# Two networks in sequence on one core: other byte offsets for the matmuls' operands

## Chip, core and metric

The kernel runs on one core of a Trainium2 chip. The metric is the device time of one execution, in microseconds (us). Times before the change are the median of three runs.

## What is computed

The reference chains two small networks on 256 tokens of 1024 features, all in fp32. The first has two layers, each with a projection `x @ w_in`, three kinds of attention (decayed softmax, stick-breaking, sparse), gates, an output projection, a layer norm, a feed-forward part (`square(relu(x @ w_ff_in)) @ w_ff_out`) and a second norm. The second network has two layers as well, on the 256 tokens and on 256 context tokens beside them:

```
x = x + 0.5 * m2 * swiglu(modulate(rms_norm(x), m0, m1), ffn_w_in[l, 0], ffn_w_out[l, 0])
x = x + m5 * mixer(modulate(rms_norm(x), m3, m4))        # layer 0: MLA, layer 1: sliding window
x = x + 0.5 * m8 * swiglu(modulate(rms_norm(x), m6, m7), ffn_w_in[l, 1], ffn_w_out[l, 1])
```

with `swiglu(h) = (silu(h @ w_g) * (h @ w_u)) @ w_out` and a hidden width of 2816. The context goes through the same steps up to the second mixer, so three of the four feed-forward units work on 512 columns (tokens and context) and the last one on 256.

## The kernel before

**Weights.** All weight matrices come from HBM in chunks of up to 2048 fp32 values per partition, into a ring of three slots `raw` (SyncE issues the transfers). For each chunk ScalarE writes `w_hi`, the chunk rounded to fp32r (`prep`, L913), and VectorE the remainder `w_lo = raw - w_hi` (L1217). The activations are split the same way into `_hi` and `_lo`.

**Products.** `product` (from L1964) issues three matmuls into one accumulator: hi by hi, hi weights by lo activations, lo weights by hi activations. Each has its own weight load. `tile` (from L1970) runs them over the k-tiles of the contraction. The weights are the stationary operand, 128 x 128; the activations are the moving one, with 256 or 512 columns of 4 bytes in each partition. The call that issues every matmul is `mm` (L1937), so all matmuls stand under that line.

**Stages.** The first block (the first network) works on 256 columns: projections and gates from `x_hi`/`x_lo`, the output projection from `m_hi`/`m_lo`, the second half of its feed-forward part from `f_hi`/`f_lo`. Then follow the feed-forward unit (0, 0), the first mixer, the units (0, 1) and (1, 0), the second mixer and the unit (1, 1). A unit (L1698 on VectorE, L2274 on TensorE) makes two passes. In a pass TensorE multiplies the modulated input `h` with 22 weight tiles over 8 k-tiles, and then the gated product `un` with 8 weight tiles over 11 k-tiles. With three matmuls per product that is 2 x 22 x 8 x 3 = 1056 matmuls on `h` and 2 x 8 x 11 x 3 = 528 on `un` in a unit. The order within a pass is written out in the code and the same before and after.

**Addresses.** Tiles are placed by hand. `fixed` (L543) lays tiles out one after the other from `base`, which is a multiple of 32: the slots `raw`, `w_hi`, `w_lo` first, each 8192 bytes per partition. Every weight tile used as an operand begins at a multiple of 512 bytes within its slot, so all of them have the same address modulo 512, that of `base`. The work region `work` begins after three small ring tiles (`t1`, `t2`, `t3`) whose start is moved up to a given address modulo 512:

```
top[0] += (base + PHASE1_OFFSET - top[0]) % BANK_SPAN
```

`at` (L593) places a tile at a number of KiB from `work`. So `x`, `f`, `m` and the operands of both mixers (`h`, `cq`, `ckv`, `om`, `ow`) all lie 192 bytes (`PHASE1_OFFSET`) from the weights, modulo 512; their k-tiles follow at 1024 or 2048 bytes. The operands of the units have places of their own in the table `UNIT_OFFSETS`, `(h, un)` for each unit, and are moved within the region to reach them:

```
h_by, un_by = ((off - PHASE1_OFFSET) % BANK_SPAN / 1024 for off in (h_off, un_off))
```

Of the kernel before, what the change touches and what calls it, by code (L numbers as in the profile page):

```python
# [166 lines left out]


BANK_SPAN = 512
PHASE1_OFFSET = 192  # L170
UNIT_OFFSETS = {(0, 0): (0, 64), (0, 1): (128, 256), (1, 0): (448, 320), (1, 1): (64, 0)}
SPLIT_TILES = (HT - 2, HT - 1)
FFN_CHUNKS = HT + len(SPLIT_TILES) + KT
assert FFN_CHUNKS % SLOTS == 0
# [357 lines left out]
def build(nc, dram, out, per_pass, measured):  # L532

    ctx = ExitStack()
    with ctx:
# [7 lines left out]
        def fixed(name, shape, dt=F32):  # L543
            size = 4 * int(np.prod(shape[1:]))
            t = nc.alloc_sbuf_tensor_at(name, shape, dt, offset=top[0])
            top[0] += (size + 31) // 32 * 32
            return t
# [26 lines left out]
        top8 = fixed("top8", [P, 2, 8])  # L574
        top[0] += (base + PHASE1_OFFSET - top[0]) % BANK_SPAN
        ring_at = top[0]
# [16 lines left out]
        def at(name, kib, shape, dt=F32):  # L593
            t = nc.alloc_sbuf_tensor_at(name, shape, dt, offset=work + int(kib * 1024))
            assert kib * 1024 + 4 * int(np.prod(shape[1:])) <= 94 * 1024, name
            return t
# [34 lines left out]
        h_of, un_of = {}, {}  # L631
        for (l, which), (h_off, un_off) in UNIT_OFFSETS.items():
            h_by, un_by = ((off - PHASE1_OFFSET) % BANK_SPAN / 1024 for off in (h_off, un_off))
            h_of[l, 2 * which] = [at(f"h_{z}{l}{which}", k + h_by, [P, KT, 2 * S], F32R) for z, k in (("hi", 0), ("lo", 16))]
# [1932 lines left out]
```

How the kernel before makes its waits and increments, by code:

```python
        @block.sync  # L722
# [4 lines left out]
            def slot_free():  # L727
                kind, k = RING_ORDER[n[0] - SLOTS] if n[0] >= SLOTS else ("main", n[0] - SLOTS)
                if kind == "main":
                    sp.wait_ge(lo_made, c.value(lo_made, k + 1 + SLOTS))
                else:
                    sp.wait_ge(mod_full, c.value(mod_full, k + 2))
# [31 lines left out]
            sp.dma_start(rows_d[0:4, :], dram["mla_q_norm_2"][0].rearrange("(t p) -> t p", p=P)).then_inc(rows_in, 16)  # L764
            sp.dma_start(rows_d[4:6, :], dram["mla_kv_norm_2"][0].rearrange("(t p) -> t p", p=P)).then_inc(rows_in, 16)
            sp.dma_start(rows_d[6:14, :], dram["c_2"][0].rearrange("(t p) -> t p", p=P)).then_inc(rows_in, 16)
            sp.dma_start(rows_d[14:22, :], dram["c_ctx_2"].rearrange("(t p) -> t p", p=P)).then_inc(rows_in, 16)
            sp.dma_start(phase[:, :], dram["constants"][:, N_FIXED:N_FIXED + N_PHASE]).then_inc(phase_in, 16)
            sp.wait_ge(raw_set, c.value(raw_set, 1))
            for i in c.passes("layers", LAYERS):
# [14 lines left out]
                def modulation(j):  # L786
                    sp.wait_ge(mod_full, c.value(mod_full, j + 1))
                    layer, step, first = MOD_GROUPS1[j // MOD_GROUP]
                    cols = bass.ds(i * (256 * step) + 256 * (first + j % MOD_GROUP), 256)
                    sp.dma_start(mod_slot, dram["mod_w_2"][layer][:, cols].rearrange("(k p) n -> p k n", p=P)
                                 ).then_inc(mod_in, c.did(mod_in, 16))
```

## Time and profile before

| | |
|---|---|
| median of three runs | 3013.84 us (3009.72 to 3018.47) |
| the profiled execution's own time | 3018.59 us |
| its span, first to last instruction | 3016.8 us |
| mean granted TensorE clock | 0.956 |
| matmuls, and as many weight loads | 17184 |
| moved by DMA | 394.47 MB |

A profile lists instructions with their engine, source line, tiles and duration. Matmuls are pipelined: one begins while the one before it drains, so a matmul's duration is longer than the time from its start to the next one's. PE stands for TensorE, PEld for its weight loads, DVE for VectorE, ACT for ScalarE. The chain is the work that ended last, followed back step by step to what released it.

### The profile page before, as it was taken

How to read it: one execution, taken by the hardware profiler on the slowest of the kernel's cores; microseconds unless marked ns; L12 is line 12 of the kernel's file. 1: busy time of each engine (PE TensorE's matmuls, PEld its weight loads, DVE VectorE, ACT ScalarE, POOL GpSimd, SP SyncE). 2: the span in 40 equal slices, each digit the busy share in tenths (PEclk: the TensorE clock that was granted, in tenths of full speed). 3: DMA queues.
4: the chain of work that ended last, by engine and by line, in shares of the span. 5: the costliest groups of instructions: out<-in, count | busy, mean ns of one | idle time of the engine just before them, and what ended most of it. 6: DMA issues, size and time to landing. Idle time of an engine off the chain costs nothing.

```text
span 3016.8 us, 45005 instructions
## 1 busy us (share of the span) xinstructions
PE 2797.9 (93%) x17184; PEld 2373.4 (79%) x17184; DVE 1561.1 (52%) x2274; ACT 1095.7 (36%) x1415; POOL 0.2 (0%) x4
## 2 busy tenths in 40 slices
PE   7899899989989969999979989999989999889897
PEld 7788799878779967777756667777777777767897
DVE  5676565667556563333464553333443333566555
ACT  3353453435345343232231432222232322335543
POOL 0000000000000000000000000000000000000000
PEclk9998999999899989999988999999999999989998
DMA  8445567554456734444422014434423445211463
GB/s 234 149 158 164 182 196 206 162 166 155 153 184 191 198 105 119 113 125 127 127 68 70 1 56 119 136 102 132 140 84 107 124 121 150 86 56 43 135 180 104
DMA packets 585234, 394.47 MB, mean 131 GB/s; under 512 B 43686, under 2 KB 579140, under 8 KB 584900
## 3 DMA queue, kind: packets, MB, share of 16 engines
q1 hardware_dynamic: 585028, 391.63, 44.7%
q8 instruction: 141, 2.31, 0.3%
q14 instruction: 65, 0.53, 0.1%
HBM read 390.54 MB, written 1.05 MB: 130 GB/s over the span
## 4 chain that ended last, share of the span: by engine, by line
PE 82%; DVE 9%; ACT 3%; issue 3%; DMA 2%; DVEq 0%; SPq 0%; ACTq 0%
PE bank L1937 82%; DVE w_lo L1217 3%; ACT w_hi L913 2%; DMA raw<-in_ffn_w_out 2%; DVE xs L1232 1%; DVE t L1232 1%; DVE t L1225 1%; DVE h_lo L1232 0%; ACT t L917 0%; DVE qk L1225 0%; DMA raw<-in_w_in 0%; DVE acc L1225 0%; DVE t L1229 0%; ACT h_hi L917 0%; DVE rings L1232 0%
## 5 line engine op out<-in xcount | busy, mean ns | idle before, releaser
L1217 DVE TENSOR_TENSOR w_lo<-raw,w_hi 128x2048 fp32r<-128x2048 f32 (+3 forms) x338 | 689.9, 2041 | 636.0 <-ACT w_hi L913 633.5
L913 ACT CAST w_hi<-raw 128x2048 fp32r<-128x2048 f32 (+3 forms) x338 | 574.8, 1701 | 829.1 <-PE bank L1937 404.9
L1937 PE MATMUL bank<-h_hi,w_hi 128*128 128x512 f32 (+1 forms) x1560 | 576.9, 370 | 52.5 <-DVE h_lo L1232 41.4
L1937 PE MATMUL bank<-h_lo,w_hi 128*128 128x512 f32 (+1 forms) x1560 | 572.2, 367 | 0.0
L1937 PE MATMUL bank<-h_hi,w_lo 128*128 128x512 f32 (+1 forms) x1560 | 571.4, 366 | 0.0
L1937 PE MATMUL bank<-x_hi,w_hi 128*128 128x256 f32 x1344 | 385.4, 287 | 30.3 <-DVE x_lo L1232 13.2
L1937 PEld LDWEIGHTS bank<-h_hi,w_hi 128*128 128x128 f32 x1560 | 298.1, 191 | 118.6 <-issue 58.4
L1937 PE MATMUL bank<-x_lo,w_hi 128*128 128x256 f32 x1344 | 378.1, 281 | 0.0
L1937 PE MATMUL bank<-x_hi,w_lo 128*128 128x256 f32 x1344 | 377.9, 281 | 0.0
L1937 PEld LDWEIGHTS bank<-h_hi,w_lo 128*128 128x128 f32 x1560 | 297.7, 191 | 50.3
L1937 PEld LDWEIGHTS bank<-h_lo,w_hi 128*128 128x128 f32 x1560 | 297.7, 191 | 50.0 <-issue 1.5
L1937 PEld LDWEIGHTS bank<-x_hi,w_hi 128*128 128x128 f32 x1344 | 257.4, 192 | 39.2 <-DVE x_lo L1232 15.4
L1937 PE MATMUL bank<-un_hi,w_hi 128*128 128x512 f32 (+1 forms) x704 | 257.9, 366 | 8.9 <-DVE xs L1232 8.3
L1937 PEld LDWEIGHTS bank<-x_lo,w_hi 128*128 128x128 f32 x1344 | 257.5, 192 | 0.0
L1937 PEld LDWEIGHTS bank<-x_hi,w_lo 128*128 128x128 f32 x1344 | 256.8, 191 | 0.0
L1937 PE MATMUL bank<-un_lo,w_hi 128*128 128x512 f32 (+1 forms) x704 | 256.5, 364 | 0.0
L1937 PE MATMUL bank<-un_hi,w_lo 128*128 128x512 f32 (+1 forms) x704 | 256.1, 364 | 0.0
L917 ACT ACTIVATE t<-bank 128x512 f32<-128x512 f32 (+1 forms) x176 | 100.6, 572 | 304.8 <-PE bank L1937 303.0
L1225 DVE TENSOR_TENSOR t<-bank,t 128x512 f32<-128x512 f32 (+1 forms) x88 | 55.0, 625 | 225.1 <-PE bank L1937 220.2
L1937 PEld LDWEIGHTS bank<-un_hi,w_hi 128*128 128x128 f32 x704 | 132.9, 189 | 36.4 <-DVE xs L1232 15.2
L1937 PEld LDWEIGHTS bank<-un_hi,w_lo 128*128 128x128 f32 x704 | 132.9, 189 | 21.3
L1937 PEld LDWEIGHTS bank<-un_lo,w_hi 128*128 128x128 f32 x704 | 133.0, 189 | 20.6
(281 smaller groups left out, 3782.2 us busy)
## 6 DMA issues: line engine op xcount, KB each, us to landing
raw<-in_ffn_w_in SPq DMA_DIRECT2D x176, 512.0 KB
raw<-in_ffn_w_out SPq DMA_DIRECT2D x64, 704.0 KB
raw<-in_w_in SPq DMA_DIRECT2D x40, 1024.0 KB
xs<-in_mod_w SPq DMA_DIRECT2D x36, 1024.0 KB, 6.8
raw<-in_mod_w SPq DMA_DIRECT2D x36, 1024.0 KB
raw<-in_w_ff_in SPq DMA_DIRECT2D x32, 1024.0 KB
raw<-in_w_ff_out SPq DMA_DIRECT2D x32, 1024.0 KB
raw<-in_w_out SPq DMA_DIRECT2D x8, 1024.0 KB
```

What stands on the lines that cost most here:

```text
L913: act.copy(w_hi[s][:, w], raw[at % SLOTS][:, w]).then_inc(hi_made, c.did(hi_made))
L917: return act.activation(o, i, func, bias=bias, scale=scale, **kw)
L1217: dve.tensor_tensor(w_lo[s][:, w], raw[r][:, w], w_hi[s][:, w].bitcast(F32), ALU.subtract).then_inc(lo_made, c.did(lo_made))
L1225: return dve.tensor_tensor(o, a, b, op)
L1232: return dve.scalar_tensor_tensor(out=o, in0=a, scalar=s1, in1=b, op0=op0, op1=op1)
L1937: ins = pe.transpose(o, l, r) if transpose else pe.matmul(o, l, r, start=start, stop=stop)
```

## The change

The constant `PHASE1_OFFSET` goes from 192 to 224, so the work region and the three ring tiles before it move up by 32 bytes, and with them all tiles placed by `at`. The table `UNIT_OFFSETS` gets other values; a unit's `h` and `un` are placed by it, whatever the region's start. Modulo 512 the operands lie at these distances from the weights:

| operand | before | after |
|---|---|---|
| first block, both mixers | 192 | 224 |
| unit (0, 0): h, un | 0, 64 | 96, 160 |
| unit (0, 1): h, un | 128, 256 | 224, 0 |
| unit (1, 0): h, un | 448, 320 | 0, 96 |
| unit (1, 1): h, un | 64, 0 | 160, 96 |

Instructions, shapes, waits and their order stay as they are.

```diff
--- before.py
+++ after.py
@@ -167,8 +167,8 @@
 
 
 BANK_SPAN = 512
-PHASE1_OFFSET = 192
-UNIT_OFFSETS = {(0, 0): (0, 64), (0, 1): (128, 256), (1, 0): (448, 320), (1, 1): (64, 0)}
+PHASE1_OFFSET = 224
+UNIT_OFFSETS = {(0, 0): (96, 160), (0, 1): (224, 0), (1, 0): (0, 96), (1, 1): (160, 96)}
 SPLIT_TILES = (HT - 2, HT - 1)
 FFN_CHUNKS = HT + len(SPLIT_TILES) + KT
 assert FFN_CHUNKS % SLOTS == 0
```

## Rows read from the trace of the kernel before

**Rows 1.** The page: busy time of each engine, and the chain by engine.

```profile
PE 2797.9 (93%) x17184; PEld 2373.4 (79%) x17184; DVE 1561.1 (52%) x2274; ACT 1095.7 (36%) x1415; POOL 0.2 (0%) x4
...
PE 82%; DVE 9%; ACT 3%; issue 3%; DMA 2%; DVEq 0%; SPq 0%; ACTq 0%
```

**Rows 2.** The chain by line, for 0:1095, 1120:1520, 1795:2555 and 2800:3000.

```profile
by line: PE bank L1937 85.5%; issue 2.5%; DVE w_lo L1217 1.5%; DVE qk L1225 1.0%; DMA raw<-in_w_in 0.9%; ACT w_hi L913 0.8%; DVE xs L1232 0.6%; DVE rings L1232 0.5%; DVE t L1225 0.5%; ACT gates L917 0.5%; DVE raw L1271 0.5%; ACT rings L917 
...
by line: PE bank L1937 87.1%; DMA raw<-in_ffn_w_out 3.5%; issue 1.8%; DVE w_lo L1217 1.6%; ACT w_hi L913 1.4%; DVE xs L1232 1.1%; DVE t L1232 1.0%; ACT h_hi L917 0.5%; DVE h_lo L1232 0.4%; DVE t L1225 0.4%; DVE acc L1225 0.4%; ACT t L917 0.
...
by line: PE bank L1937 88.8%; DMA raw<-in_ffn_w_out 4.1%; DVE w_lo L1217 1.7%; ACT w_hi L913 1.4%; issue 1.4%; DVE xs L1232 1.0%; DVE t L1232 0.3%; SPq L740 0.3%; DVE acc L1225 0.2%; ACT t L917 0.2%; ACT h_hi L917 0.1%; DVE h_lo L1232 0.1%;
...
by line: PE bank L1937 61.6%; DVE w_lo L1217 16.1%; ACT w_hi L913 13.3%; DVE xs L1232 4.0%; issue 3.2%; DVE t L1225 0.4%; DVE acc L1225 0.4%; ACTq L1089 0.3%; ACT sqt L917 0.2%; DVEq L1251 0.2%; ACTq L911 0.1%; ACT un_hi L917 0.0%; ACT t L9
```

**Rows 3.** The chain in order of time: start us, us, what (350 to 560).

```profile
362.61 185.29 PE bank L1937 x1596
```

**Rows 4.** Stretches: us, PE busy (x matmuls), granted clock, DMA share, GB/s.

```profile
908.00:923.00 15.00, 15.00 (x135) 1.00 0.44 135
926.00:946.00 20.00, 20.00 (x172) 1.00 0.78 246
950.00:970.00 20.00, 20.00 (x179) 1.00 0.63 197
972.00:998.00 26.00, 26.00 (x223) 1.00 0.69 196
1001.00:1081.00 80.00, 80.00 (x682) 1.00 0.76 212
1220.00:1250.00 30.00, 30.00 (x134) 1.00 0.55 159
1294.00:1314.00 20.00, 20.00 (x89) 1.00 0.44 127
1891.00:1921.00 30.00, 30.00 (x131) 1.00 0.56 160
1967.00:1987.00 20.00, 20.00 (x90) 1.00 0.39 114
2293.00:2323.00 30.00, 30.00 (x130) 1.00 0.55 160
2369.00:2389.00 20.00, 20.00 (x89) 1.00 0.38 112
1537.00:1562.00 25.00, 25.00 (x109) 1.00 0.49 115
...
2806.00:2862.00 56.00, 56.00 (x478) 1.00 0.53 148
2866.00:2894.00 28.00, 28.00 (x236) 1.00 0.79 221
```

**Rows 5.** Groups by form: line, engine, tiles, shape, count | busy, mean ns | idle.

```profile
L1937 PE MATMUL bank<-h_hi,w_hi 128*128 128x512 f32 x1144 | 458.2, 401 | 44.6 <-DVE h_lo L1232 36.8 <-DVE xs L1232 2.8 <-DVE kd L1235 2.0
...
L1937 PE MATMUL bank<-un_hi,w_hi 128*128 128x512 f32 x528 | 208.1, 394 | 8.9 <-DVE xs L1232 8.3
...
L1937 PE MATMUL bank<-x_hi,w_hi 128*128 128x256 f32 x1344 | 385.4, 287 | 30.3 <-DVE x_lo L1232 13.2 <-DVE cond_st L1225 12.0 <-ACT rings L917 5.0
...
L1937 PE MATMUL bank<-f_hi,w_hi 128*128 128x256 f32 x512 | 143.9, 281 | 0.0
...
L1937 PE MATMUL bank<-m_hi,w_hi 128*128 128x256 f32 x128 | 37.4, 292 | 0.4 <-DVE mods L1225 0.4
...
L1937 PE MATMUL bank<-om_hi,w_hi 128*128 128x512 f32 x64 | 25.4, 397 | 1.4 <-DVE om_lo L1225 1.4
...
L1937 PE MATMUL bank<-cq_hi,w_hi 128*128 128x512 f32 x48 | 19.9, 415 | 8.1 <-DVE cq_lo L1225 7.1 <-DVE qn L1235 0.9
```

**Rows 6.** Tile h_hi, its writers: count, ns min/median/max, first and last start.

```profile
L917 ACT ACTIVATE h_hi<-t,mods x88: 492/507/513, 1122.1 to 2804.8; 128x256 fp32r<-128x256 f32 x88
L1232 DVE SCALAR_TENSOR_TENSOR h_lo<-t,mods,h_hi x88: 475/479/486, 1123.1 to 2805.4; 128x256 fp32r<-128x256 f32 x88
```

## Prediction

> **What bounds the kernel now.** I read the busy table and the chain first [rows 1]. TensorE is busy for 2797.9 of 3016.8 us, and the chain that ended last runs over its matmuls for 82% of the span; VectorE stands in it with 9%, ScalarE with 3%, DMA with 2%. Next the chain stage by stage [rows 2]: matmuls hold 85.5% of it in the first block (0 to 1095 us), 87.1% and 88.8% in the three feed-forward units of 512 columns, but only 61.6% in the last unit, of 256 columns, where the preparation of the weights (L1217, L913) has 29%. One piece alone is 1596 matmuls in 185.29 us without a break [rows 3]. So what decides the time is the distance in time from one matmul's start to the next.
>
> That distance is read from equal stretches of back-to-back matmuls [rows 4]: TensorE is busy throughout at a granted clock of 1.00 (the 2.4 GHz level), and a stretch plus one matmul's duration (0.39 us for 512 columns, 0.28 us for 256, as the means of un and f show [rows 5]), divided by the count, is the spacing. Beside each I put the byte distance of the moving operand from its weights, modulo 256, from the table of offsets in the code: the weights' columns start 512 bytes apart, so only the operand's offset is left.
>
> - 512 columns. Distance 0: 226.8 ns (30.39 us over 134; h of unit (0, 0), from 1220) and 226.6 (256 bytes; un of (0, 1), 1967). Distance 64: 229.1 twice (un of (0, 0), 1294; 320 bytes, un of (1, 0), 2369). Distance 128: 232.0 (h of (0, 1), 1891). Distance 192: 233.8 (448 bytes; h of (1, 0), 2293) and 232.9 (first mixer, 1537).
> - 256 columns. Distance 192: 113.2 and 113.3 in some stretches, 117.9, 117.8 and 117.7 in others (first block, from 908 to 1081). Distance 64: 117.7 (h of (1, 1), 2806). Distance 0: 119.8 (un of (1, 1), 2866).
>
> The same shape on the same engine thus takes up to 6.6 ns longer, by where its operand lies. Over the lowest spacing (226.7 and 113.2) the extras are 0, 2.4, 5.3 and 6.6 ns for 512 columns and 0, 4.5 and 6.6 for 256. At 2.4 GHz 6.6 ns is 16 columns, that is 64 bytes of an operand row; the values between look like that step taken in some matmuls and not in others.
>
> **The change part by part.** No instruction, transfer or wait is added, taken away or moved in its queue; only addresses change, by multiples of 32 bytes. Counts are from the groups by form [rows 5]: a 512-column unit has 1056 matmuls on h and 528 on un (3 units make 3168 of the 3 x 1144 on h and all of the 3 x 528 on un), the last unit has 1056 and 528 of 256 columns. What is saved on TensorE counts with the stage's share of the chain: 0.88 in the units, 0.855 in the first block, 0.62 in the last unit.
>
> 1. Unit (1, 0), h from 448 to 0: both distances have rows. 1056 x 6.6 ns = 7.0 us, times 0.88: -6.1 us. Unit (0, 1), un from 256 to 0: nothing.
> 2. Operands of 512 columns that go to 96, 160 or 224: un of (0, 0) and (1, 0) give back 528 x 2.4 = 1.3 us each, h of (0, 1) 1056 x 5.3 = 5.6, the mixers' 600 (88 + 64 + 48 per product, on h, om and cq), which go from 192 to 224 with the work region, 600 x 6.6 = 4.0; h of (0, 0) has nothing to give. Together 12.2, times 0.88: -10.7 us. They then pay an unknown extra e on 3768 matmuls: 3.3 us for each ns of e.
> 3. The last unit, h 64 to 160 and un 0 to 96: gives back 1056 x 4.5 + 528 x 6.6 = 8.2, times 0.62: -5.1 us; it then pays 1.0 us for each ns of an unknown extra f.
> 4. The first block, everything from 192 to 224. On x, f and m there are 3 x (1344 + 512 + 128) = 5952 matmuls. The 1536 on f pay 4.5 ns now; the others stand in either state, about half and half (of the four stretches shown from 908 two are low and two high), 2.25 on average: 6.9 + 4416 x 2.25 = 9.9, together 16.8 us, times 0.855: -14.4 us. They then pay f: 5.1 us for each ns. The few hundred on other tiles, woven into attention, are left out.
> 5. The writers. ScalarE's writes of h take 492 to 513 ns and VectorE's 475 to 486 over five different offsets [rows 6], so an offset moves them by some 10 ns at most: 176 of them, 2 us if all were on the path, and most are covered by matmuls of the tile before. I take nothing. The second mixer's 480 matmuls of 256 columns can give or take 2 us and are left out. Attention multiplies operands that both lie in the work region; their distance stays.
>
> Sum: -36.3 + 3.3 e + 6.1 f (in us, with e and f in ns).
>
> No row shows 96, 160 or 224; all seven offsets of before (0, 64, 128, 192, 256, 320, 448) are multiples of 64. Bounds from the rows: e = f = 0 gives -36 us, e = f = 6.6 gives +26 us. I take e = 2.4, the row of distance 64, and f = 2.2, the middle of the two states that distance 192, 224's neighbour, shows for 256 columns. My reason for the low end: the extra comes in steps of 64 bytes and all measured offsets are whole multiples of 64, so operand and weights always begin at the same point of such a step; half a step apart they should ask for the same piece at the same moment less often. That is an inference, not a row. Then -36.3 + 7.9 + 13.4 = -15.0 us.
>
> A rule of the Trainium skill speaks against this. By its page "SBUF — State Buffer", section "A bandwidth-pool intuition that's wrong (but worth ruling out)", TensorE has a second, independent read port for loading weights. By that rule a distance between the two reads costs nothing and the sum would be 0; the trace does not agree as far as it goes, with 226.7 against 233.4 ns for the same shape [rows 4].
>
> **Which time.** The profiled execution took 3018.59 us, its span 3016.8, the rest lies around it. It stands 4.75 us above the median of 3013.84. 3018.6 - 15.0 = 3003.6; put to the median, 2999 us.
>
> **The rivals.**
> - *The cost runs smoothly with the distance.* Then 96 pays 3.9 (between 2.4 and 5.3), 160 pays 6.0, 224 pays 3.3 at 512 columns: (1584 x 3.9 + 528 x 6.0 + 1656 x 3.3) x 0.88 = 13 us. At 256 columns 224 lies between 2.8 (today's mean) and 6.6, so 4.7: 24 us, and the last unit pays 4. Sum -36.3 + 41 = +5 us: 3019. For it: 0, 2.4, 5.3, 6.6 rise in order. Against: the fall from 6.6 at 192 to 0 at 256 is no smooth rise, and 256 columns show two states at one distance.
> - *Slower: a row that begins half a step in touches one piece more.* A 2048-byte row cut in 64-byte pieces then has 33 instead of 32, a 1024-byte row 17 instead of 16, and each matmul on 96, 160 or 224 pays the full 6.6 ns: +26 us, 3040. It decides from e = f = 3.9 on (-36.3 + 9.4 x 3.9 = 0). The first block would carry it, with 5.1 of the 9.4 us per ns. For it: the step is 64 bytes. Against: nothing in the trace begins half a step in.
> - *The distance is not the cause.* If two separate ports serve the reads, the spacings belong to the stage or the buffer, the changed offsets do nothing and the time stays at 3014. The rule of the Trainium skill named above would have it so. Against: offsets 0 and 256, 64 and 320, 192 and 448 pair up over different units [rows 4].
>
> **How the numbers follow.** Within 0.3% (9 us) is about what a measurement of this kernel can tell from no change. The forecast gets 0.50 (its own range 2977 to 3006, nearly all of it faster), the smooth curve 0.20 (mostly no change), the extra piece 0.20 (slower), the independent ports 0.10 (no change). Faster 0.48, same 0.28, slower 0.24. The low end is the floor, 3013.84 - 36.3 = 2977. Upward the range takes in both unchanged cases and the extra piece where it is half paid: 3028.
>
> **What would show it.** In the same windows: h of (1, 0) at 227 ns is certain if the distance counts; the others tell e and f directly. The forecast holds if the long stretch of the first block (1596 matmuls) takes under 184.5 us (1596 x (2.2 - 3.4) = -1.9) and h of (0, 1) comes below 230 ns. If the 512-column operands at 96 and 160 stand at 233 ns or above and that stretch takes over 189 us, the extra piece is right. Longer idle before matmuls on h, or writes of h beyond 513 ns, would mean that the writers count after all.

## The result and the profile after

The change makes the kernel slower by 0.38%: 3024.43 us (median of 17 runs) against 3012.16 us (17 runs of before beside them), ratio 1.0038, 95% interval 1.0027 to 1.0049. By the ratio that is +11.4 us, with 8 to 15 us inside the interval (the medians lie 12.3 apart; below, too, a difference in us is the ratio's). One run of e_units, at 6969 us, was slow and is left out below. The forecast was -15 us: the time lies in the range given, on the wrong side of no change.

First the page of after: busy time of each engine, then the chain by engine, as in [rows 1].

```profile
PE 2803.4 (93%) x17184; PEld 2373.6 (79%) x17184; DVE 1561.9 (52%) x2274; ACT 1095.9 (36%) x1415; POOL 0.2 (0%) x4
...
PE 83%; DVE 9%; ACT 3%; issue 3%; DMA 1%; DVEq 0%; ACTq 0%; SPq 0%
```

Counts are the same, VectorE and ScalarE differ by less than 1 us from [rows 1], and TensorE has 5.5 us more. Nothing new stands in the chain. Next the chain in order of time (start us, us, what), the two long pieces of the first block, which answer to [rows 3].

```profile
362.28 189.22 PE bank L1937 x1596
...
901.71 189.22 PE bank L1937 x1596
```

Before, the second layer's piece was:

```profile
903.07 186.91 PE bank L1937 x1596
```

The same 1596 matmuls took 185.29 us before in the first layer and 186.91 in the second; now 189.22 in both. The forecast needed less than 184.5. Then the stretches of [rows 4], at their new places (us, PE busy and matmuls, granted clock, DMA share, GB/s): two of x and one of f in the first block, then h and un of the units (0, 0), (0, 1) and (1, 0) in turn, the first mixer, and h and un of the unit (1, 1).

```profile
907.00:922.00 15.00, 15.00 (x129) 1.00 0.43 135
...
972.00:998.00 26.00, 26.00 (x222) 1.00 0.68 190
1002.00:1082.00 80.00, 80.00 (x679) 1.00 0.75 211
1223.00:1253.00 30.00, 30.00 (x130) 1.00 0.56 160
1299.00:1319.00 20.00, 20.00 (x87) 1.00 0.44 132
1900.00:1930.00 30.00, 30.00 (x130) 1.00 0.56 160
1975.00:1995.00 20.00, 20.00 (x90) 1.00 0.41 121
2298.00:2328.00 30.00, 30.00 (x134) 1.00 0.56 160
...
2374.00:2395.00 21.00, 21.00 (x92) 1.00 0.34 102
...
1546.00:1571.00 25.00, 25.00 (x109) 1.00 0.53 125
2811.00:2867.00 56.00, 56.00 (x479) 1.00 0.52 142
2871.00:2899.00 28.00, 28.00 (x236) 1.00 0.79 224
```

Read as in the prediction (stretch plus one matmul's duration, divided by the count; a count can be off by one, which is 1% where it is near 90: windows of 19.5 to 21 us around 2374 give 231.7 to 235.1 for un of (1, 0)), they give:

| distance | 512 columns, ns | 256 columns, ns |
|---|---|---|
| 0 | 226.6 (un of (0, 1)), 226.8 (h of (1, 0)) | |
| 96 | 233.8 (h of (0, 0)), 232.5 (un of (1, 0)) | 119.8 (un of (1, 1)) |
| 160 | 234.4 (un of (0, 0)) | 117.5 (h of (1, 1)) |
| 224 | 233.8 (h of (0, 1)), 232.9 (mixer) | 118.2 to 118.4 (x, f) |

The starts of single matmuls, where a whole group is taken, give 233.3 for 96 and 224, 234.2 for 160, and 118.3 for the 256 columns at 224. At 512 columns every distance that was new costs about as much as the dearest of before; at 256 columns 96 does, while 160 and 224 lie at about the higher of 192's two values (117.8). h of (1, 0), which came to 0, is the one that gained (233.8 to 226.8). The first block has lost its cheap stretches: in [rows 4] two of the four on x stand at 113.2 and 113.3, here none does. The writers of h are where they were [rows 6] (tile h_hi, its writers: ns min/median/max):

```profile
L917 ACT ACTIVATE h_hi<-t,mods x88: 492/507/513, 1123.1 to 2811.6; 128x256 fp32r<-128x256 f32 x88
L1232 DVE SCALAR_TENSOR_TENSOR h_lo<-t,mods,h_hi x88: 476/480/487, 1124.0 to 2812.1; 128x256 fp32r<-128x256 f32 x88
```

So the extra time is on TensorE's matmuls. One reading does not fit yet: the first write of h comes at 1122.1 us before and at 1123.1 after, so in these two executions the first block took only 1.0 us longer, with two long pieces that are 6.2 us longer together. The part on the clock, below, comes back to this. What was open: is it the distance, as the prediction held (theory B, below), the place of a row within a 64-byte step, as the "extra piece" rival had it (theory A), or the stage and what else runs there (theory C)?

### The profile page after: what moved, and what is told of

It reads as the page before. It is cut to its first block, busy times and chain, and to the rows that moved or that the text cites. A ratio compares the mean times of both kernels' runs of the same rounds, so it can differ in the third digit from the quotient of the medians.

```text
span 3022.7 us, 45005 instructions
## 1 busy us (share of the span) xinstructions
PE 2803.4 (93%) x17184; PEld 2373.6 (79%) x17184; DVE 1561.9 (52%) x2274; ACT 1095.9 (36%) x1415; POOL 0.2 (0%) x4
## 4 chain that ended last, share of the span: by engine, by line
PE 83%; DVE 9%; ACT 3%; issue 3%; DMA 1%; DVEq 0%; ACTq 0%; SPq 0%
PE bank L1937 83%; DVE w_lo L1217 3%; ACT w_hi L913 2%; DVE xs L1232 1%; DVE t L1232 1%; DVE t L1225 1%; DVE h_lo L1232 1%; DMA raw<-in_ffn_w_out 0%; ACT t L917 0%; DMA raw<-in_w_in 0%; DVE qk L1225 0%; DVE acc L1225 0%; DVE t L1229 0%; DVE gates L1225 0%; ACT x_hi L917 0%
```

## The experiments

**m1_map: the cost by itself.** None of the reference's computation is in it: TensorE alone multiplies constant tiles, in groups of 96 matmuls of the kernel's own pattern (hi by hi, hi by lo, lo by hi over eight k-tiles), one group for each distance in steps of 16 bytes, and all groups once more in reversed order. The edit is a TensorE program of lines like these (columns, byte offset of the weights, byte offset of the moving operand):

```
for l, r, a, z in steps(512, 0, 96): ins = pe.matmul(bank[7][:, 0:512], l, r, start=a, stop=z)
...
for l, r, a, z in steps(512, 32, 128): ins = pe.matmul(bank[4][:, 0:512], l, r, start=a, stop=z)
```

> Leaves the whole computation out: groups of 96 back-to-back matmuls (the same three products per k-tile as the kernel) at chosen addresses, one source line for each group, so that the spacing is the distance between two lines' starts over 96. Distances of 0 to 240 bytes in steps of 16, for 512 and for 256 columns, with the weights on a multiple of 512 bytes, then distances in steps of 32 with the weights 32 bytes further; then all of it once more in reverse order. Theory A (a moving row that begins in the middle of a 64-byte piece touches one piece more, wherever the weights lie): with the weights shifted by 32 the distances 0, 64, 128, 192 of 512 columns cost 233 ns or more, and 32, 96, 160, 224 there go back to 227 to 233. Theory B (only the distance between the two operands counts): the shifted groups repeat the unshifted ones within 0.5 ns, so 226.7, 229, 232.3, 233.3 at 0, 64, 128, 192 and 233 to 234 at 96, 160, 224. Theory C (the spacing belongs to the stage or to other engines' traffic, not to addresses): all groups of one width stand within 1 ns. At 256 columns A and B both expect 117 to 120 at 96, 160, 224, and 113.3 or 117.8 at 192.

The timeline of TensorE (start us, us of the group, engine, line). The first eight rows shown are 512 columns at distances 0, 32, 64, 96, 128, 160, 192 and 224, then 256 columns at 0, 192 and 224, then 512 columns with weights and moving operand both moved up by 32 bytes, at distances 0, 64, 96 and 160.

```profile
42.03 21.92 PE L60 MATMUL bank<-x,w 128*128 128x512 f32 x96
...
86.03 22.57 PE L62 MATMUL bank<-x,w 128*128 128x512 f32 x96
...
130.82 22.15 PE L64 MATMUL bank<-x,w 128*128 128x512 f32 x96
...
174.99 22.58 PE L66 MATMUL bank<-x,w 128*128 128x512 f32 x96
...
219.59 22.48 PE L68 MATMUL bank<-x,w 128*128 128x512 f32 x96
...
264.29 22.64 PE L70 MATMUL bank<-x,w 128*128 128x512 f32 x96
...
308.95 22.56 PE L72 MATMUL bank<-x,w 128*128 128x512 f32 x96
...
353.88 22.56 PE L74 MATMUL bank<-x,w 128*128 128x512 f32 x96
...
398.04 11.67 PE L76 MATMUL bank<-x,w 128*128 128x256 f32 x96
...
534.22 11.05 PE L88 MATMUL bank<-x,w 128*128 128x256 f32 x96
...
556.55 11.52 PE L90 MATMUL bank<-x,w 128*128 128x256 f32 x96
...
579.16 21.95 PE L92 MATMUL bank<-x,w 128*128 128x512 f32 x96
...
623.36 22.15 PE L94 MATMUL bank<-x,w 128*128 128x512 f32 x96
645.34 22.57 PE L95 MATMUL bank<-x,w 128*128 128x512 f32 x96
...
690.15 22.65 PE L97 MATMUL bank<-x,w 128*128 128x512 f32 x96
```

A group is 95 spacings and one duration, which is some 0.17 us longer than a spacing; so a spacing is (us - 0.17) / 96. For 512 columns: 226.6, 233.3, 229.0, 233.4, 232.4, 234.1, 233.2, 233.2 ns in the order of the distances. Distances 0, 64, 128 and 192 repeat the kernel's 226.7, 229.1, 232.0 and 232.9 to 233.8 with no other engine at work, so theory C falls. The four half-step distances cost 6.6 to 7.5 ns each: the half step that the prediction took for cheap is dear everywhere. With weights and operand both 32 bytes up, the spacings are 226.9, 229.0, 233.3 and 234.2: those of distances 0, 64, 96 and 160, although every operand row now begins elsewhere. At distance 0 a row then begins half a 64-byte step in and pays nothing; at distance 96 it begins on a whole step and pays in full. So theory A falls too: what counts is the distance between the two operands, not where a row begins. For 256 columns distance 0 is among the dearest (119.8), 192 stood at 113.3, 224 at 118.2. The reversed pass repeats the distances that the kernel uses within 1.4 ns, most of them within 0.2. It does not repeat all others: 240 bytes gave 226.7 ns in one pass and 236.6 in the other at 512 columns, and 144 bytes gave 118.7 and 113.3 at 256. So at some distances something besides the distance counts as well, and this map does not show what.

**e_first and e_units: the two parts of the change, one each.** e_first is before with the region moved alone, e_units before with the units' table alone.

```diff
-PHASE1_OFFSET = 192
+PHASE1_OFFSET = 224
```

> Only the work region moves (224 instead of 192); the units keep their offsets of before. If the first block carries the loss: x, f and m go from 116 ns on average (113.3 or 117.8) to 118.3, 5952 x 2.3 x 0.855 = +11.7 us, about 3024 (+0.39%). Rival, the units carry it: this run is within 3 us of before. Rival, a kinder clock in the first block gives the spacing back (half-rate stretches before 1070 us fell from 109 to 85 us in the two profiles): the spacing is 118.3, but the time is only 2 to 5 us over before.

```diff
-UNIT_OFFSETS = {(0, 0): (0, 64), (0, 1): (128, 256), (1, 0): (448, 320), (1, 1): (64, 0)}
+UNIT_OFFSETS = {(0, 0): (96, 160), (0, 1): (224, 0), (1, 0): (0, 96), (1, 1): (160, 96)}
```

> Only the units' table changes; the work region stays at 192. By the spacings: h of (0, 0) 1056 x 6.7 = +7.0 us, un of (0, 0) +2.7, h of (0, 1) +1.1, h of (1, 0) -6.6, un of (1, 0) +2.3, together 6.5, times 0.88: +5.7 us, about 3018 (+0.19%). If the units carry the whole loss: +12 us, 3024. If the first block carries it alone: within 2 us of before.

e_first: 3022.64 us (7 runs), ratio 1.0038 [1.0018, 1.0058] to the 3011.47 of before beside it: +11.4 us. e_units: 3016.15 us (11 runs), ratio 1.0023 [1.0008, 1.0039]: +6.9 us. The long pieces of the chain in e_first (start us, us, what):

```profile
359.69 189.21 PE bank L1937 x1596
...
899.02 189.23 PE bank L1937 x1596
```

and in e_units:

```profile
364.62 185.29 PE bank L1937 x1596
...
899.04 186.83 PE bank L1937 x1596
```

The region's move gives the first block after's 189.2 us, without the units' table; the table leaves the first block at before's times. Both parts cost time. The move by 32 bytes has the higher ratio, but the intervals of the parts (5 to 18 and 2 to 12 us) overlap. Together they would be +18.3 us; both at once measured +11.4, which the intervals allow.

**m2_width: does the collision come from the bytes of the weight load?** Again nothing of the reference is computed. If moving rows and weight rows met on the way, a weight tile of fewer columns should cost less. The second half puts one other matmul ahead of runs of 256 columns at distance 192.

```
for l, r, a, z in steps(512, 0, 0, 96): ins = pe.matmul(bank[2][0:96, 0:512], l, r, start=a, stop=z)
...
pe.matmul(bank[5][:, 0:2], w[:, 4:4 + P], x[:, 0:2], start=True, stop=True)
```

> Leaves the whole computation out: groups of 96 back-to-back matmuls again, one source line each. First part: the stationary operand is cut from 128 to 96, 64 and 32 columns, at distances 0, 64, 128, 192, 96, 224 for 512 columns and 0, 64, 192, 224 for 256. If the reads of the weight load collide with those of the moving row (theory B's mechanism), what stands above 213.3 and 106.7 ns (512 and 256 columns at 2.4 GHz) falls with the width: a quarter of the weights leaves a quarter, 226.7 to about 217 and 233.3 to 218 to 220. If the extra belongs to the moving row's own reads, the spacing does not depend on the width. Second part, for distance 192 at 256 columns, which the kernel shows at 113.3 or 117.8: before each group one matmul of 2, 64 or 256 columns whose weights begin 0, 8, 16, 24, 32 or 40 bytes further. If the state is set by where the two streams stand to each other when the run begins, the groups fall into both states by that shift, the same in both repeats; if it is chance, the repeats differ.

TensorE's timeline: 512 columns at distance 0 with weights of 128, 96, 64 and 32 columns; 256 columns at distance 0 with the same four widths; then a run of 256 columns at 192 behind a matmul of 2 columns whose weights begin 16 bytes into the tile.

```profile
41.35 21.93 PE L60 MATMUL bank<-x,w 128*128 128x512 f32 x96
63.11 22.25 PE L61 MATMUL bank<-x,w 128*96 128x512 f32 x96
85.20 22.24 PE L62 MATMUL bank<-x,w 128*64 128x512 f32 x96
107.27 22.41 PE L63 MATMUL bank<-x,w 128*32 128x512 f32 x96
...
574.45 11.66 PE L84 MATMUL bank<-x,w 128*128 128x256 f32 x96
585.95 11.30 PE L85 MATMUL bank<-x,w 128*96 128x256 f32 x96
597.08 11.05 PE L86 MATMUL bank<-x,w 128*64 128x256 f32 x96
607.97 11.04 PE L87 MATMUL bank<-x,w 128*32 128x256 f32 x96
...
774.50 11.55 PE L105 MATMUL bank<-x,w 128*128 128x256 f32 x96
```

For 512 columns at distance 0 narrower weights do not lower the spacing: 226.7, 230.0, 229.9 and 231.7 ns. With 32 columns of weights it lies between 230.5 and 239.4 ns at the six distances, far from the 217 to 220 that was expected of a collision in proportion to the weights' bytes, so that explanation found no support. The other branch, no change with the width, did not hold either (each width was run once): for 256 columns at distance 0 the spacing goes from 119.7 to 115.9, 113.3 and 113.2 ns, and for 512 columns at distance 224 from 233.2 to 229.0 (96 columns of weights), 231.6 and 239.4 (32). So the width of the weight load bears on the cost, in no simple proportion, and what happens inside stays open.

The groups of 256 columns at distance 192 behind one other matmul have means of 113.4 to 114.5 or of 117.7 to 118.7 ns (11.55 us is 118.5). The first half of a group can be dearer; by the starts of single matmuls the second half of each is at 113.3 or at 117.8, never between. Of the 18 groups 17 repeated their state when the series ran a second time.

**e_zero512 and e_zero: the other way round.** If the distance is the cause, the distances with the lowest spacing must make the kernel faster than both. First the three units of 512 columns go to distance 0, then the last unit to 192 as well.

```diff
-UNIT_OFFSETS = {(0, 0): (0, 64), (0, 1): (128, 256), (1, 0): (448, 320), (1, 1): (64, 0)}
+UNIT_OFFSETS = {(0, 0): (0, 0), (0, 1): (0, 0), (1, 0): (0, 0), (1, 1): (64, 0)}
```

> The kernel before with h and un of the three 512-column units all at distance 0, work region and last unit as before. Theory B from the measured spacings: h of (0, 1) 1056 x 5.6 = 5.9 us, h of (1, 0) 1056 x 6.6 = 7.0, un of (0, 0) and (1, 0) 1.2 each, together 15.3, times 0.88: -13.5 us, about -0.45%. If the saved time is lost again to waits for weights or to the clock: less than half of it.

```diff
-UNIT_OFFSETS = {(0, 0): (0, 64), (0, 1): (128, 256), (1, 0): (448, 320), (1, 1): (64, 0)}
+UNIT_OFFSETS = {(0, 0): (0, 0), (0, 1): (0, 0), (1, 0): (0, 0), (1, 1): (192, 192)}
```

> As the one before, and the last unit's h and un at 192. If both run at 113.3 ns: 1056 x 4.4 + 528 x 6.6 = 8.1, times 0.62: 5 us more, -18 us against before (-0.6%). If they fall into the 117.8 state: h gains nothing, un 1.1 us, so -14 us.

e_zero512: 3006.0 us (12 runs), ratio 0.9967 [0.9949, 0.9984], -9.9 us where -13.5 was expected. e_zero: 2994.1 us (12 runs), ratio 0.9935 [0.9914, 0.9956], -19.6 us where -18 was expected. Stretches of e_zero (same columns as above): h of (0, 1), un of (0, 1), and h of the last unit in its first and second pass.

```profile
1889.00:1919.00 30.00, 30.00 (x134) 1.00 0.54 155
1964.00:1984.00 20.00, 20.00 (x90) 1.00 0.36 107
...
2791.00:2847.00 56.00, 56.00 (x478) 1.00 0.54 149
2890.00:2945.00 55.00, 55.00 (x488) 1.00 0.54 154
```

h of (0, 1) stands at 226.8 ns, where it had 232.0 before and 233.8 after: three values of one line in one place of the program, by its address alone. The last unit at 192 shows both states in one execution, 117.7 ns in the first pass and 113.3 in the second.

**e_pin and e_unpin: can the cheap state be had on purpose?** e_zero with one extra matmul ahead of each of four runs of the first block's feed-forward part; its result is overwritten. In e_pin its weights begin 16 bytes in, in e_unpin at 0.

```diff
                 for k in range(16):
+                    if k in (0, 3, 7, 11):
+                        pe.wait_ge(lo_made, c.value(lo_made, n[0] + 1 + SLOTS))
+                        pe.wait_ge(ra.free, ra.awaited())
+                        mm(ra.banks[ra.at % 2][:, 0:S], w_hi[n[0] % SLOTS][:, 4:4 + P], x_hi.rearrange("p k s -> p (k s)")[:, 16:16 + S], True, True)
                     two_tiles(parts(chunk(), KT, 256), ra, xk, a_full)
```

> The offsets are those of e_zero. In each layer of the first block, TensorE gets four extra matmuls of 256 columns, one ahead of each run of back-to-back matmuls of the feed-forward part (at its chunks 0, 3, 7 and 11); their result is overwritten by the next matmul. The extra matmul's weights begin 16 bytes into the slot and its moving operand lies at distance 240; in m2_width such a matmul ahead of a run at distance 192 left all of the run at 113.4 ns (four extra matmuls with weights 8 to 32 bytes in, twice). Theory 1 (the state of a run is set by how it begins): all 768 matmuls on x and all 768 on f of each layer stand at 113.3 to 113.5 ns, in both layers, where e_zero had about half of x and all of f at 117.8. The long piece of the chain then takes about 186.9 - (384 + 768) x 4.5 ns + 4 x 0.12 = 182.2 us in both layers, against 186.9 twice in e_zero. Against executions in which the state of f falls either way (185 us on average) that is worth about 3 us per layer, so 2988 to 2991 us beside e_zero's 2994, ratio 0.9915 to 0.993. Theory 2 (the state is chance, or set by something that the extra matmul does not change): the pieces stay between 183 and 187.4 us, with high and low runs mixed, and the time at e_zero's 0.9935.

> The same as e_pin, but the extra matmuls' weights begin at the slot's start, so that their distance is 0; in m2_width such a matmul left the run at 117.7 ns, twice. Theory 1 (the state is set by how a run begins): all 1536 matmuls on x and f of each layer at 117.7 to 117.9 ns, and the long piece at about 186.9 + 384 x 4.5 ns + 4 x 0.12 = 189.1 us in both layers; about 4 us per layer above the average of e_zero, so some 3000 to 3003 us, ratio 0.996 to 0.997, 12 us above e_pin. Theory 2: no difference to e_pin, pieces between 183 and 187.4 us with mixed runs.

e_pin: 2984.78 us (6 runs), ratio 0.9911 [0.989, 0.9931]; e_unpin: 2990.66 us (6 runs), 0.9913 [0.989, 0.9937]. The medians lie 6 us apart, but the ratios and the means (2987.3 and 2988.1 us) hardly do: no difference is shown. The long pieces of the chain in e_pin:

```profile
365.93 182.93 PE bank L1937 x1600
...
894.40 182.92 PE bank L1937 x1600
```

and in e_unpin:

```profile
360.89 188.01 PE bank L1937 x1600
...
903.01 181.32 PE bank L1937 x1600
```

e_unpin, which should have been dear in both layers, has the dearest and the cheapest piece in one execution. The extra matmul does not pin a run: the four runs on x are low, high, low, low in both layers of e_pin (the first theory wanted four lows), high, low, high, high and then low, high, low, low in e_unpin. In e_zero they alternate throughout (low, high, low, high), and in e_zero512 too (high, low, high, low in its first layer). So a run's state goes with that of the run before it, across the small matmuls between them. The second and third run are always the opposite of the one before them; the fourth is so in all eight layers at 192 without the extra matmul (before, e_units, e_zero512, e_zero), and the same as the third in all four layers with either extra matmul; f keeps the state of the fourth run. That is what the extra matmul changed: f, 768 matmuls, takes the state of the first run instead of the opposite one, and in three of the four layers that was the cheap one. The state of the first run differs between layers and executions, and what sets it stays open. m2_width's tie between a run's beginning and its state therefore says nothing of a run that inherits another state. e_pin has the lowest median, but its interval overlaps that of e_zero; that it is faster than e_zero is not shown, that both beat before and after is.

## Why the prediction was wrong

The frame held: what decides is the spacing of matmuls, and the spacing follows the operand's distance from its weights. The sum -36.3 + 3.3 e + 6.1 f gets the right sign, and at equal clock about the right size (below), when it is given the measured extras. The step that failed is the choice of e and f within the bounds.

- **e = 2.4 was chosen, 6.7 measured.** Over the floor of 226.7 ns, distances 96 and 224 cost 6.6 and 160 costs 7.5, weighted by the 3768 matmuls 6.7: 3.3 x 6.7 = +22 us instead of +7.9. The reason given, that operands half a step apart should meet less often, was marked as an inference, and it is wrong: in m1_map 32, 96, 160 and 224 are all at 233.2 to 234.1 ns, as dear as 192 or dearer, while 64 has 229.0.
- **f = 2.2 was chosen, about 5 measured.** 256 columns at 224 stand at 118.3 ns, 5.1 over the floor, in one state only: 5.1 x 5.1 = +26 us for the first block, against 14.4 given back, so +11.6. e_first, which moves just that (and the mixers, worth nothing by their spacings), measured +11.4; the closeness is in part luck, since it ran at a higher clock (below). The last unit pays 4.2 on h and 6.8 on un: (1056 x 4.2 + 528 x 6.8) x 0.62 = 5 us, which is what it gave back. That 224 would share the two states of its neighbour 192 was the wrong step here: 192 and 224 are 4.9 ns apart in m1_map (113.3 against 118.2).
- **The certain term was right.** h of (1, 0) from 448 to 0 stands at 226.8 ns, 7 below before. The costs of writers taken as nothing were right as well [rows 6].
- **The sum with measured extras:** -36.3 + 22 + 26 + 5 = +17 us, of which the units and mixers have +5 (e_units measured +6.9). After measured +11.4, with 15 at the end of its interval. That the time still lies in the forecast's range is luck: 17 us over before would be above 3028.

The missing part goes with the granted clock, which an account by spacings leaves out. Two stretches, before (us, busy times of PE, PEld, DVE, ACT and POOL, granted clock, DMA share, GB/s):

```profile
260.00:300.00 40.00, 37.91 (x209) 30.90 (x209) 22.58 (x27) 10.57 (x10) 0.00 (x0) 0.70 0.49 159
...
800.00:840.00 40.00, 37.91 (x213) 31.04 (x213) 22.73 (x27) 10.58 (x10) 0.00 (x0) 0.70 0.49 159
```

and after:

```profile
260.00:300.00 40.00, 36.52 (x255) 29.62 (x256) 28.70 (x33) 12.09 (x11) 0.00 (x0) 0.96 0.61 198
...
800.00:840.00 40.00, 36.52 (x257) 29.72 (x258) 28.78 (x33) 12.08 (x11) 0.00 (x0) 0.96 0.59 194
```

In both places before ran at the 1.2 GHz level for 60% of 40 us (a clock of 0.70 is 0.6 x 0.5 + 0.4), after for 8%: 46 and 44 matmuls more got done in the same time. After gives some of that back elsewhere: from 0 to 260 us its clock is 0.93 against 0.97. All in all the half-rate stretches before 1095 us fell from 109 to 85 us. At half the rate 24 us hold 12 us of full-rate work less, as far as TensorE was busy in them (an estimate); that would take back the first block's +11.6 and explain why the units begin only 1.0 us later.

The mean clock of every run is on record. The 24 runs with the region at 224 (after and e_first) have 0.960 on average, from 0.958 to 0.964; the 51 runs of before beside the experiments have 0.956, from 0.950 to 0.962 (a 52nd, at 0.914, is left out). A straight line through these 51 falls by 1.4 us for each 0.001 of clock. Means of the runs, brought to equal clock by that line (an estimate, good to a few us), stand beside the sums by spacing like this, in us over before:

| run | as measured (means) | at equal clock | sum by spacings |
|---|---|---|---|
| after | +12 | +18 | +17 |
| e_first | +11 | +15 | +12 |
| e_units | +7 | +7 | +5 |
| e_zero512 | -10 | -12 | -13.5 |
| e_zero | -19 | -17 | -14 to -18 |

So the spacings account for all five within about 3 us once the clock is taken out. Why the runs at 224 have the higher clock stays open: e_pin, with the region at 192, had 0.70 in the first of the two places and 0.96 in the second, and that the offset causes it is not shown.

Of the rivals, the **extra piece** had the size right (6.6 ns on the new offsets, "96 and 160 at 233 ns or above", the long stretch above 189 us) and the reason wrong: with the weights moved along, the cost is gone (m1_map, 226.9). Its +26 us was too much, since for 256 columns 224 pays 5.1 and not 6.6, and the clock gave some back. The **smooth curve** named +5 us, nearer to the outcome than the forecast, but its values for 96 (3.9) and 224 (3.3) were not met. That **the distance is not the cause** falls: the rule of the Trainium skill, page "SBUF — State Buffer", section "A bandwidth-pool intuition that's wrong (but worth ruling out)", of an independent second read port for weight loads, would let all groups of one width in m1_map stand at one spacing, and those of 512 columns shown above go from 226.6 to 234.1 ns. m2_width, where the spacing changes with the width of the weights but not in proportion to it, does not show that the two reads share a port either.

## What to carry to other kernels

Where fp32r matmuls with a weight load each run back to back, the byte distance of the moving operand from its weights is worth up to 3% for 512 columns and 6% for 256: measure all distances in one small program before placing tiles, and take the cheapest for each width (here 0 for 512 columns; for 256 columns 192, which has a dear state too). Do not fill in an unmeasured address from its neighbours or from a picture of the mechanism: 32 bytes beside a cheap distance lay dear ones (0 and 32 at 512 columns: 226.6 and 233.3 ns; 192 and 224 at 256: 113.3 and 118.2). When a bound like "e from 0 to 6.6 ns" carries the sign of the forecast, and no row is nearer to one end, the forecast should be no firmer than the bound.

## What was not expected of the hardware

- The cost over the distance is no curve: for 512 columns 226.6 (0), 233.3 (32), 229.0 (64), 233.4 (96), 232.4 (128), 234.1 (160), 233.2 (192), 233.2 (224) ns; and distance 0, the cheapest for 512 columns, is among the dearest for 256 (119.8 against 113.3). At 240 bytes two passes of one program gave 226.7 and 236.6 ns.
- At one distance, 192, runs of 256 columns have two spacings, 113.3 and 117.8 ns, each kept for hundreds of matmuls (768 on f in one go). Which one holds goes with the state of the run before, across the small matmuls between them; the same kernel differs in this between layers, and by up to 6.7 us on one piece (188.01 against 181.32). Distance 64 showed both values too: 117.8 in m1_map, 113.3 in m2_width. At 224 only one was seen, 118.2 to 118.4.
- A weight tile of 32 columns instead of 128 made the spacing at distance 0 longer for 512 columns, 231.7 against 226.7 ns, and shorter for 256, 113.2 against 119.7.
- The runs with the region at 224 have a higher mean granted clock than those of before, 0.960 against 0.956, although their matmuls stand further apart.
